# Multiplying the identity into an unread bank at the head of prompt mixing

**Profile.** One profiled execution on the slowest core, in us unless ns is written; L12 is line 12 of the kernel. 1 busy time (PEld: TensorE's weight loads), 2 busy tenths in 40 slices (PEclk: granted clock), 3 DMA queues, 4 the chain that ended last, 5 costly groups with the idle time before them and its releaser, 6 DMA issues. The chain is left out here.

```text
span 1940.8 us, 41181 instructions
## 1 busy us (share of the span) xinstructions
PE 1752.3 (90%) x16969; PEld 1490.3 (77%) x16969; DVE 1164.2 (60%) x2079; ACT 676.3 (35%) x1467; POOL 538.6 (28%) x413
## 2 busy tenths in 40 slices
PE   6999996898899989988797996999999899989995
PEld 5999993676666666666576875999999888768884
DVE  7611025557776675665343898666666465565887
ACT  2221212344544544544232133322322244444441
POOL 0000003322232222222100455555565330322510
PEclk9999996898999999998698997999999999999997
DMA  5552230110111011010516231444444487555553
GB/s 189 187 192 95 73 95 20 49 49 14 70 63 61 2 61 62 2 61 13 149 24 240 91 116 44 131 138 144 150 126 125 146 287 237 166 176 164 194 183 121
DMA packets 155079, 218.86 MB, mean 113 GB/s; under 512 B 32290, under 2 KB 94394, under 8 KB 153876
## 3 DMA queue, kind: packets, MB, share of 16 engines
q1 hardware_dynamic: 153572, 211.53, 33.1%
q0 software_dynamic: 1328, 4.78, 0.6%
HBM read 151.66 MB, written 65.43 MB: 112 GB/s over the span
## 5 line engine op out<-in xcount | busy, mean ns | idle before, releaser
L1513 PE MATMUL c_p<-c_d_b_hi,c_d_a_hi 128*128 128x512 f32 x448 | 177.9, 397 | 14.2 <-DVE c_d_b_lo L1306 13.8
L1513 PE MATMUL c_p<-c_d_b_lo,c_d_a_hi 128*128 128x512 f32 x448 | 176.2, 393 | 0.0
L1513 PE MATMUL c_p<-c_d_b_hi,c_d_a_lo 128*128 128x512 f32 x448 | 175.9, 393 | 0.0
L1300 DVE TENSOR_TENSOR c_d_a_lo<-c_a_raw,c_d_a_hi 128x512 fp32r<-128x512 f32 x112 | 92.3, 824 | 62.4 <-ACT c_d_a_hi L1087 62.0
L1477 PE MATMUL c_p<-c_T_hi,c_up_op_hi 128*128 128x288 f32 x512 | 111.6, 300 | 12.7 <-DVE c_T_lo L1210 10.3
L1087 ACT ACTIVATE c_d_a_hi<-c_a_raw 128x512 fp32r<-128x512 f32 x112 | 70.2, 627 | 137.3 <-PE c_p L1513 128.2
L1513 PEld LDWEIGHTS c_p<-c_d_b_hi,c_d_a_hi 128*128 128x128 f32 x448 | 85.3, 190 | 37.1 <-issue 14.7
L1477 PE MATMUL c_p<-c_T_lo,c_up_op_hi 128*128 128x288 f32 x512 | 111.4, 300 | 0.0
L1477 PE MATMUL c_p<-c_T_hi,c_up_op_lo 128*128 128x288 f32 x512 | 111.3, 299 | 0.0
L1206 DVE TENSOR_TENSOR c_up_op_lo<-c_up_raw,c_up_op_hi 128x512 fp32r<-128x512 f32 x80 | 93.6, 1175 | 26.8 <-ACT c_up_op_hi L1022 26.8
L307 ACT ACTIVATE a_o<-a_pO 128x308 f32<-128x308 f32 (+1 forms) x80 | 32.7, 408 | 217.7 <-PE a_pO L446 200.9
(11 more groups left out here) (495 smaller groups left out, 4477.3 us busy)
## 6 DMA issues: line engine op xcount, KB each, us to landing
c_a_raw<-scratch_ops SPq DMA_DIRECT2D x112, 256.0 KB, 2.8
c_d_r<-w_down SPq DMA_DIRECT2D x96, 256.0 KB, 3.2
c_up_raw<-w_up SPq DMA_DIRECT2D x32, 512.0 KB, 5.2
scratch_ops<-c_hid SPq DMA_DIRECT2D x64, 256.0 KB, 2.5
scratch_ops<-c_h_sum SPq DMA_DIRECT2D x48, 256.0 KB, 2.0
scratch_p<-a_o SPq DMA_DIRECT2D x72, 154.0 KB, 1.8
m_pr<-w_in SPq DMA_DIRECT2D x8, 1232.0 KB, 7.8
m_pr<-scratch_p SPq DMA_DIRECT2D x8, 1232.0 KB, 5.3
```

Of the source, the lines that this page charges most:

```text
L1300: dve.tensor_tensor(lo[:, :], a_raw[a % 4][:, :], hi[:, :].bitcast(F32), ALU.subtract).then_inc(S("da_lo"), 1)
L1513: last = pe.matmul(bank, d_a[a % DA_RING][x][:, P * p:P * p + P], d_b[b % DB_RING][w][:, :], start=m in (1, 2, 5) and j == 0 and n == 0, s ...
```

**Old kernel.**

- median of 3 runs: 1950.86 us
- profiled execution: 1942.62 us, span 1940.8 us
- mean granted TensorE clock: 0.948
- TensorE busy: 1752.3 us, 90%
- VectorE busy: 1164.2 us, 60%
- ScalarE busy: 676.3 us, 35%
- prompt mixing begins: at 300.2 us of the span

**Computes.**

```python
pr, pm, last = _project(hp, zeros, w_in[l], mu_shift[l])
o_rw, s_fin = _rwkv7(pr, zeros, *rw)          # low-rank decay, a, gate; recurrence over tokens
c_p, kr_p = _mla_latent(pm, kv_norm_g[l], cos_p, sin_p)   # RMS norm of the latent, rotary keys
kn, vv = _mla_expand(c_p, w_kvb[l])
o_at = _mla_prompt_attention(qn, qr, kn, kr_p, vv, cid_p)
```

**Modification.** On tile 0 alone, TensorE multiplies the identity by the identity into the first 128 columns of the score bank: 60 times before it waits for the latent, and 12 times before it waits for the low-rank inputs. Nothing reads these products.

```diff
                 if step == "turn_latent":
-
+                    if i == 0:
+                        spin(pe, SC[:, 0:P], ident, ident, 60)
                     pe.wait_ge(S("c_ready"), i + 1)
                     pe.wait_ge(S("kr_ready"), i + 1)
...
                 if step == "turn_lora":
+                    if i == 0:
+                        spin(pe, SC[:, 0:P], ident, ident, 12)
                     pe.wait_ge(S("la_ready"), 2 * i + 2)
```

**After the run.** Run time went up by 0.72%.

The changed kernel has a median of 1963.48 us in 7 runs (1956.46 to 1966.16), the kernel before 1946.68 us in 7 runs of the same comparison (1944.05 to 1952.32). The ratio is 1.0072, with a 95% interval from 1.0053 to 1.0092: slower by 14.0 us of 1946.68 (0.0072 x 1946.68), between 10 and 18. The two medians lie 16.8 us apart, within that interval.

A forecast was written before the change was run, and what follows sets the result against it. It took a latency chain through ScalarE, VectorE and GpSimd as the bound: first turn 7.7 us late, next 8.7, copy 6.9, about 5.5 reaching the keys; possibly 1 to 3 more. Forecast 1957.0 us, range 1950.0 to 1963.0.

The forecast's parts named there:

- the direction: Whole kernel: slower, forecast 1957.0 us; chances 0.48 slower, 0.37 within 0.3%, 0.15 faster.
- the rule: Start of prompt mixing: the products stand in program order ahead of ready work, making the first turn 7.7 us late.
- The first term: Row of 60 products before the first turn: 12.9 us at full clock, ending near 313.1, first turn 7.7 us late.
- an extra of 1 to 3 us: Row of products: if the clock is at half for part of it, 1 to 3 us are added.
- The second term: VectorE before its keys: about 1.4 us of slack; the copy comes 6.9 us late, about 5.5 reach the keys.
- the clock in the second tile: Past 325 us: TensorE is half idle, so the clock falls as before and little is won there.
- The other side: Clock full to 353, the second tile's dense work gives back 6 to 8 us, time 1949; chance of faster 0.15.

**Why the direction was right and the size too small.**

**What made the kernel slower.** TensorE works through its queue in order, and 60 products of the identity are 16.5 us of queue in front of a turn whose input was ready 5.1 us after the stage began. The turn started 11.3 us late, and the head of prompt mixing is one chain across the engines, so the first state update came 10.3 us late. Making TensorE wait idle for about as long, with no product at all, gave 10.7 at the same place; 120 products instead of 60 lengthened the row by 12.1 us and delayed the first state update by 12.1. A half-clock spell in the second tile was 13.6 us long instead of 3.4 and added 3.7. That makes 14.0 us at the second state update of the profiled execution. The measured ratio of 1.0072 is 14.0 us of 1946.68 too, but to the digit that is luck: its interval goes from 10 to 18, and the profiled stage ends 17.4 us late.

**The direction and the rule were right.** The prediction said that the products stand in program order ahead of ready work and that their length, less the wait, is the loss. It forecast 1957.0 us, 6.1 above the median known then; the change cost 14.0, and 1963.48 lies half a microsecond above the range's end of 1963.0.

**The first term was mis-sized: the row's length.** The prediction reckoned 60 products at the full clock, 12.9 us, and kept the half clock outside the sum, as an extra of 1 to 3 us. The row took 16.5 us, and 15.3 in a second profile. At full clock 60 products take 13.4: with 120 of them the row was 28.66 us long, against 15.27 with 60 and as long a time at the lower clock. The remaining 3.1 and 1.9 us are the half clock: it was at 0.50 for the first 6 us of the row in one profile, and fell 1.3 us into the row for 3.4 us in the other. The clock that the row is to hold had to be won back by the row itself, at half speed. The first turn was 11.3 late instead of 7.7.

The Trainium skill ("TensorE: Matmul & The Clock Gate", section "HAM oscillation — how this bites in real kernels") tells of kernels whose waits let the clock fall, so that the next work starts cold. The trace agrees in the first of these profiles, where the row began at 0.50 after TensorE's 3.55 us of idle time; in the second, after 3.54 us, it began at 1.00 and fell to 0.50 only 1.3 us later.

**The second term was wrong: the slack on VectorE.** The prediction let VectorE swallow 1.4 us, and counted 1.7 us of gain from full-clock products ahead of the keys, which were to come 5.5 us late. They came 10.3 late. Of these 4.8 us more, 3.6 are there already at the first turn, and the slack makes up most of the rest. The low-rank result itself did gain its 1.7 us (the first low-rank product was 12.4 late, ScalarE's copy 10.7). But what VectorE was busy with before the keys, the normalisation of the keys' squares, is itself fed by ScalarE from an instruction that stands behind the second turn, so it moved with the turn: it began 8.4 us into the stage before and 20.8 after, 12.4 later. After the change it ends at 327.85, and the keys follow at 327.78 in VectorE's pipeline; the low-rank result had been ready a microsecond earlier (ScalarE's copy at 325.34, then 0.63 us on GpSimd from 326.12). So in the change VectorE's own chain, not TensorE, set when the keys came. Some 2 us did come back, from elsewhere: one small VectorE instruction took 2.25 us before and 0.16 after:

```profile
304.62 7.03 POOL L2232 MEMSET b_kT<- 1x8320 f32 x1
...
308.71 0.68 DVE L2470 TENSOR_REDUCE b_stat<-b_tmp 16x8 f32<-16x512 f32 x1 [2.82 <-ACT b_tmp L2342]
309.42 2.25 DVE L2471 TENSOR_SCALAR b_stat<-b_stat 16x8 f32<-16x8 f32 x1
```

These are the kernel before. GpSimd's memset of 7.03 us ran beside it, and the two end within 0.02 us of each other (311.67 and 311.65). With 12 products the memset also ran beside it, it took 2.50 us, and the ends again lie 0.02 us apart. In the other six profiles the memset was over before it began, and it took 0.16. That the memset held VectorE up is inferred from these times; no run takes the memset away alone.

**A term was missing: the clock in the second tile.** The prediction expected the clock to fall as before past 325 us, and so no change behind the head. It did fall, but a spell at the lower level in the second tile, 3.4 us long before, lasted 13.6 us in all five profiles with 24 or more products, and 3.4 us in those with none or 12. It cost 3.6 to 4.3 us. Whether the early products lengthen it is not settled: the long spell is also found just where the clock fell later in the work, 0.73 us or more after TensorE's idle time before that piece had ended, where it was 0.54 or less in the other three. Why the stage then loses up to a few us more until its end (17.4 at the last update in one profile of the change, 20.8 in the other, 10.0 with the idle wait) is not settled either; the executions differ there.

**The other side did not come about.** A clock at full through to the second tile, which would have made the kernel faster, was not there: it was 0.70 from 330 to 335 and 0.50 from 340, when VectorE's chain left TensorE mostly idle again.

**What to carry to other kernels.**

Work that only keeps an engine busy is a queue in front of real work: size it by the wait that it fills, at the clock that it will really get, and read in the trace whether the engine still idles for its input afterwards. Before such warming is tried, ask which engine bounds the stretch that is to gain; here the chain through ScalarE and VectorE did, and doubling TensorE's rate shortened the way from the first low-rank product to the first state update from 37.7 us (with TensorE waiting idle instead) to 36.7. What is taken for slack has to be followed back too: work that is itself fed through the delayed instruction is no slack.

**What the runs showed of the hardware.**

The clock's changes do not fall at one place of a kernel's work. In two profiles of the same kernel TensorE's granted clock fell from 1.00 to 0.50 once 0.8 us before the row of products and once 1.3 us after its start, with idle times of 3.55 and 3.54 us before the row; the row took 16.5 and 15.3 us.

TensorE's busy time alone did not tell its clock either. In the kernel before it was busy 5.00 of 5.00 us at a clock of 0.50 (310 to 315), in the change 13.18 of 13.60 us at 0.50 (380.8 to 394.4), in the same work in which three other profiles had 1.00 back after 3.4 us.

A small VectorE instruction (16x8, f32) beside a 7.03 us memset on GpSimd took 2.25 and 2.50 us and ended within 0.02 us of the memset; alone it took 0.16. Its neighbours were not held up: a reduction of 16x512 elements right before it took 0.68 us beside the memset and 0.67 without.
